# Feed-forward by a Strassen scheme of an encoder layer: a fourth block in front at the entry, weight sums one product ahead, loads in another order

## The chip, the cores and the metric

The program runs on one core of a Trainium2 chip. The time is the device time of one execution in microseconds (us); the comparisons use the median of several runs. Every number below that carries no other note comes from one profiled execution of the kernel before. The profile names the engines PE (TensorE, with PEld for its weight loads), DVE (VectorE), ACT (ScalarE), POOL (GpSimd) and SP (SyncE, whose only work here is to issue DMAs).

## The reference

Two request groups of 512 tokens of width 1024 go through one encoder layer in float32. Attention, Fourier mixing and cross-attention come first. The part that the change touches is the feed-forward:

```python
gu = jnp.einsum('bsd,dn->bsn', rmsnorm(x, ln_ffn_g), w_gate_up)   # D_FF = 2816
g, up = gu[..., :D_FF], gu[..., D_FF:]
return x + jnp.einsum('bsf,fd->bsd', jax.nn.silu(g) * up, w_down)
```

and after it a final `rmsnorm(x, final_norm_g)` gives the two outputs.

## The kernel before

Each float32 matmul is three matmuls: every operand is split into a rounded high part (ScalarE copies it to the fp32r type) and a low part (operand minus high part, by GpSimd or VectorE), and TensorE adds high x high, high x low and low x high (`three`, lines 1701 to 1703).

The feed-forward treats the two groups together as a 2 x 2 block product and uses a Strassen-Winograd scheme: seven products P1 to P7 of block sums take the place of eight.

The **gate-up stage** has NQ = 22 blocks q (gate and up in turn) with seven products each, 154 in all. `VISITS` gives their order; `product(v)` is one of them on TensorE, 12 matmuls of 512 columns. Its weights come from `gu_raw` (one block of 1 MB, two in turn) or, for P5, P6, P7 and P3, from `w_sum`, which `weight_sums(q)` fills with four VectorE operations. ScalarE rounds a weight tile into a ring of RING = 6 slots (`visit_hi`), GpSimd makes the low part (`visit_lo`). Before the loop in full order, the first AHEAD = 3 blocks have their P1 and P2 in front, since these need group 0 alone. Group 1 is normed meanwhile (`h3_tok`), transposed on TensorE into PSUM banks (`B1_BANK`), copied to `hf` by ScalarE, and the input sums for P5, P3, P6, P7 and P4 are made from `hf` by VectorE, rounded by ScalarE (`t_hi`) and given their low parts by VectorE (`t_low`) or GpSimd (`tile_lo`). P1's result is copied out of its bank by `p1_copy(q)` before P2 is added to it.

The **down stage** has seven products in the order P1, P2, P3, P5, P6, P7, P4 with CHUNKS = 11 tiles each, 77 tiles w = 11 i + c, and 12 matmuls a tile. A tile needs an activation block, stored in memory and loaded again to `a_raw` (four slots, `load_a(w)`), and a block of `w_down` in `wd`, where all 44 blocks have their own place (`load_wd(j, c)`; j = 0 is b11, 1 is b21, 2 is b22, 3 is b12). ScalarE rounds both (`down_hi`), GpSimd makes the low part of the activation (`down_lo`), VectorE that of the weight (`down_weight`). With two slots a tile the ring holds three tiles: tile w+3 is rounded when tile w has been multiplied. The four weight sums (b12-b11, b22-b12, b22-b11, b21-b22) are made in place by VectorE at the head of `down_weight` for P5, P6, P7 and P4, each just before ScalarE rounds it.

Each engine runs its instructions in the order written, and waits on counted semaphores stand between them; that order is by hand. SyncE's order in the down stage is the loop over w with `load_wd(i + 1, c)`, for (i, c) = divmod(w - 4, 11), ahead of `load_a(w)`, and `load_a(w)` waits until GpSimd has made the low part of tile w-4:

```python
if w >= 4:
    sp.wait_ge(w_ready.sem, w_ready.at(G, NV + w - 4 + 1))
sp.wait_ge(stored, 16 * 7 * (c + 1))
sp.dma_start(a_raw[:, w % 4, :], a_mem[SCRATCH[DOWN[i]], c]).then_inc(a_in[w % 4], 16)
```

`last_norm` and `last_root` norm the finished tokens of group 0 within P7 and those of group 1 after P4.

## Time and profile before

| | us |
|---|---|
| median of 3 runs | 1535.35 (1534.1 to 1535.95) |
| profiled execution, own time | 1536.23 |
| its span | 1534.4 |
| TensorE (PE) busy | 1415.9, 92% |
| VectorE (DVE) busy | 868.3, 57% |
| GpSimd (POOL) busy | 720.5, 47% |
| ScalarE (ACT) busy | 670.4, 44% |
| mean granted clock of TensorE | 0.974 of full |

The span is the time from the first to the last instruction; the execution's own time has 1.83 us more around it. Matmuls are pipelined: one of 512 columns is shown with 0.39 us, but the next starts 0.23 us after it at full clock, so busy time says where TensorE stands still and not how fast it works. The feed-forward begins near 813 us, and its down stage at 1265.91 us. The granted clock is given as a share of full speed in a stretch; its two levels are 2.4 GHz (1.0) and 1.2 GHz (0.5).

### The profile page before, as it was taken

To read this page: it belongs to the slowest core of one execution; us is meant where nothing else is said; L and a number is where in the kernel's file an instruction comes from. 1 tells how busy PE (TensorE), PEld (TensorE's weight loads), DVE (VectorE), ACT (ScalarE), POOL (GpSimd) and SP (SyncE) were. 2 spreads that over 40 slices of the span, in tenths; PEclk is the share of its full clock that TensorE was granted. 3 is DMA by queue.
4 is the path that set the end of the run, shared out by engine and by line. 5 is a ranking of instruction groups with operands and counts; after the bars stand their busy time and mean duration, and the time that the engine had idled before them with its cause. 6 is when DMAs were issued, how large, how long until landed. Compare 5 with 4: busy or idle time off the path is not lost. (4 is left out here: it accounts for less than half of the span.)

```text
span 1534.4 us, 19163 instructions
## 1 busy us (share of the span) xinstructions
PE 1415.9 (92%) x6928; PEld 1182.3 (77%) x6928; DVE 868.3 (57%) x1190; ACT 670.4 (44%) x1291; POOL 720.5 (47%) x584
## 2 busy tenths in 40 slices
PE   6998899999999988999998699999999997999767
PEld 4987678887889766888787488888888885886556
DVE  2557843224444695330636876666666654567886
ACT  4346855535325486553535423333333332434333
POOL 3443236841444432595145845555555542444452
PEclk9999999999999999999998899999999998999979
DMA  7311024522322200454152133233333337853213
GB/s 250 84 53 42 0 90 125 178 63 69 96 56 72 69 1 21 145 172 117 56 161 86 55 104 103 103 104 103 103 105 106 106 103 240 302 157 85 73 55 137
DMA packets 95641, 159.15 MB, mean 104 GB/s; under 512 B 8128, under 2 KB 40768, under 8 KB 95552
## 3 DMA queue, kind: packets, MB, share of 16 engines
q1 hardware_dynamic: 94976, 155.88, 31.7%
q10 hardware_dynamic: 576, 2.10, 0.4%
q8 instruction: 54, 0.88, 0.2%
q14 instruction: 35, 0.29, 0.1%
HBM read 129.37 MB, written 28.57 MB: 103 GB/s over the span
## 5 line engine op out<-in xcount | busy, mean ns | idle before, releaser
L622 POOL TENSOR_TENSOR w_lo<-w_raw,w_hi 128x512 fp32r<-128x512 f32 (+2 forms) x234 | 302.8, 1309 | 285.4 <-ACT w_hi L776 284.2
L776 ACT ACTIVATE w_hi<-w_raw 128x512 fp32r<-128x512 f32 (+2 forms) x234 | 139.1, 604 | 267.8 <-PE ps L1703 259.6
L1701 PE MATMUL ps<-h_hi_P,w_hi 128*128 128x512 f32 x616 | 241.9, 393 | 14.7 <-DVE gate L1556 10.8
L1702 PE MATMUL ps<-h_lo_P,w_hi 128*128 128x512 f32 x616 | 240.8, 391 | 0.0
L1703 PE MATMUL ps<-h_hi_P,w_lo 128*128 128x512 f32 x616 | 240.7, 391 | 0.0
L622 POOL TENSOR_TENSOR w_lo<-w_sum,w_hi 128x512 fp32r<-128x512 f32 x88 | 117.4, 1337 | 123.8 <-ACT w_hi L776 123.8
L622 POOL TENSOR_TENSOR w_lo<-a_raw,w_hi 128x512 fp32r<-128x512 f32 x77 | 102.3, 1329 | 149.9 <-ACT w_hi L776 149.9
L1701 PE MATMUL ps<-w_hi 128*128 128x512 f32 x308 | 126.3, 410 | 35.4 <-DVE w_lo L1174 24.3
L1701 PEld LDWEIGHTS ps<-h_hi_P,w_hi 128*128 128x128 f32 x616 | 116.4, 189 | 40.9 <-POOL w_lo L622 11.2
L1701 PE MATMUL ps<-w_hi,act_hi 128*128 128x512 f32 (+1 forms) x384 | 140.8, 367 | 1.6 <-issue 1.6
L1703 PE MATMUL ps<-w_hi,act_lo 128*128 128x512 f32 (+1 forms) x384 | 140.1, 365 | 0.0
L1702 PE MATMUL ps<-w_lo,act_hi 128*128 128x512 f32 (+1 forms) x384 | 140.1, 365 | 0.0
L1703 PEld LDWEIGHTS ps<-h_hi_P,w_lo 128*128 128x128 f32 x616 | 116.3, 189 | 24.5
L1702 PEld LDWEIGHTS ps<-h_lo_P,w_hi 128*128 128x128 f32 x616 | 116.5, 189 | 23.9
L1174 DVE TENSOR_TENSOR w_lo<-wd,w_hi 128x512 fp32r<-128x512 f32 x77 | 82.0, 1066 | 84.3 <-ACT w_hi L776 72.6
L1703 PE MATMUL ps<-w_hi,w_lo 128*128 128x512 f32 x308 | 123.2, 400 | 0.0
L1702 PE MATMUL ps<-w_lo,w_hi 128*128 128x512 f32 x308 | 123.1, 400 | 0.0
L622 POOL TENSOR_TENSOR w_lo<-gu_raw,w_hi 128x512 fp32r<-128x512 f32 x60 | 89.7, 1495 | 66.1 <-ACT w_hi L776 65.0
L776 ACT ACTIVATE w_hi<-w_sum 128x512 fp32r<-128x512 f32 x88 | 54.8, 626 | 123.0 <-PE ps L1703 79.3
L1701 PEld LDWEIGHTS ps<-w_hi 128*128 128x128 f32 x308 | 60.0, 195 | 59.5 <-issue 39.7
L776 ACT ACTIVATE w_hi<-wd 128x512 fp32r<-128x512 f32 x77 | 48.0, 623 | 84.9 <-DVE wd L1603 31.4
L776 ACT ACTIVATE w_hi<-a_raw 128x512 fp32r<-128x512 f32 x77 | 48.2, 626 | 82.0 <-PE ps L1703 66.8
(227 smaller groups left out, 3137.1 us busy)
## 6 DMA issues: line engine op xcount, KB each, us to landing
gu_raw<-in_w_gate_up SPq DMA_DIRECT2D x22, 1024.0 KB, 5.5
a_raw<-a_mem SPq DMA_DIRECT2D x77, 256.0 KB, 2.8
w_raw<-in_w_xkv SPq DMA_DIRECT2D x64, 256.0 KB, 3.0
a_mem<-down_sum SPq DMA_DIRECT2D x44, 256.0 KB, 2.6
wd<-in_w_down SPq DMA_DIRECT2D x44, 256.0 KB, 3.8
a_mem<-act_t SPq DMA_DIRECT2D x33, 256.0 KB, 2.1
w_raw<-in_w_out SPq DMA_DIRECT2D x32, 256.0 KB, 2.7
w_raw<-in_w_xq SPq DMA_DIRECT2D x32, 256.0 KB, 2.9
```

Source lines behind the costliest of these rows:

```text
L622: return nc.gpsimd.tensor_tensor(out, whole, hi.bitcast(F32), ALU.subtract)
L776: return nc.scalar.activation(out, in_, ACT.Copy)
L1174: return nc.vector.tensor_tensor(out, whole, hi.bitcast(F32), ALU.subtract)
L1701: nc.tensor.matmul(out, s_hi, m_hi, start=start, stop=False, skip_group_check=more)
L1702: nc.tensor.matmul(out, s_hi, m_lo, start=False, stop=False, skip_group_check=more)
L1703: return nc.tensor.matmul(out, s_lo, m_hi, start=False, stop=stop, skip_group_check=more)
```

## The change

At the entry, AHEAD becomes 4: P1 and P2 of block 3 join the front, in PSUM bank 7 (`bank_x`), with their weights loaded to slots 4 and 5 of `w_raw` (`early_raw`). The first sums of weights move ahead of group 1's norm. Four of the eight transposed banks of group 1 are no longer copied: ScalarE and VectorE read them from PSUM (`from_b22`). P3's and P7's low parts move from GpSimd to VectorE, P4's difference from VectorE to GpSimd, and product 5 now stands between the two halves of the transposes. In the down stage each weight sum is made one product earlier (b12-b11 in P3, and so on), and b21-b22 is made by GpSimd; a load of `wd` signals a ring of eight semaphores; SyncE's loop has w - 7 in the place of w - 4; `y_gain` is loaded at w = 44; the additions and norms of group 0 near the end are moved by some tiles. The diff, cut to its core:

```diff
-    AHEAD = 3
+    AHEAD = 4
+    EARLY = 2 * AHEAD
+    WD_RING = 8
-    VISITS = ([(q, "P1") for q in range(AHEAD)] + [(q, "P2") for q in range(AHEAD)]
+    VISITS = ([(q, "P1") for q in range(3)] + [(q, "P2") for q in range(3)] + [(3, "P1"), (3, "P2")]
...
-        B1_BANK = (3, 4, 5, 6, 7, 3, 4, 5)
+        B12_BANK = (3, 4, 5, 6)
+        B22_BANK = (4, 3, 5, 6)
+        def bank_x(q):
+            return 7 if q == 3 else BANK_X[q % 3]
+        DIFFS = {"P5": (1, 1), "P6": (5, 2), "P7": (6, 2)}
+        ROUNDS = {"P5": (1, 2), "P3": (2, 2), "P6": (9, 1), "P7": (13, 1), "P4": (17, 1)}
+        def early_raw(v):
+            return v if v < RING else v - 2
...
@@ SyncE
             spill(0)
             load_group(1)
+            first_tile(6)
+            first_tile(7)
             sp.wait_ge(psum_free.sem, psum_free.at(G, 0))
             spill(1)
...
-                if j >= 1:
-                    sp.wait_ge(wd_ready, (j - 1) * CHUNKS + c + 1)
+                if i >= WD_RING:
+                    sp.wait_ge(wd_in[i % WD_RING], i // WD_RING * 16)
...
             for w in range(4):
                 load_a(w)
                 load_wd(0, w)
-            store(CHUNKS - 1)
             for c in range(4, CHUNKS):
                 load_wd(0, c)
-            sp.wait_ge(visit_done, NV)
-            sp.dma_start(y_gain[:], final_norm_g.partition_broadcast(P)).then_inc(y_gain_in, 16)
-            sp.wait_ge(stored, 16 * 7 * CHUNKS)
-            for w in range(4, NW2):
-                i, c = divmod(w - 4, CHUNKS)
+            for w in range(4, 7):
+                load_a(w)
+            store(CHUNKS - 1)
+            for w in range(7, NW2):
+                i, c = divmod(w - 7, CHUNKS)
                 if i < 3:
                     load_wd(i + 1, c)
                 load_a(w)
...
+                if w == 4 * CHUNKS:
+                    sp.wait_ge(visit_done, NV)
+                    sp.dma_start(y_gain[:], final_norm_g.partition_broadcast(P)).then_inc(y_gain_in, 16)
@@ GpSimd
+                if f == 3:
+                    visit_lo(RING)
+            for n in range(RING + 1, RING + 4):
                 visit_lo(n)
+            pool.wait_ge(hf_ready, KD)
             for k in range(4):
-                tile_lo("P3", k, hf[:, 0, k, :], 4 + k + 1)
+                pool.wait_ge(t_diff, diff_count("P6", k))
+                nc.gpsimd.tensor_tensor(hf[:, 1, k, :], hf[:, 1, k, :], hf[:, 0, k, :],
+                                        ALU.subtract).then_inc(t4_diff, 1)
...
+                if i == 4:
+                    b21, b22 = wd[:, CHUNKS + c, :], wd[:, 2 * CHUNKS + c, :]
+                    pool.wait_ge(b22_diff, c + 1)
+                    nc.gpsimd.tensor_tensor(b21, b21, b22, ALU.subtract).then_inc(b21_diff, 1)
@@ ScalarE
+            for f in range(4):
+                first_hi(f)
 ...
+            for f in range(4, KD):
+                first_hi(f)
...
+            for k in range(4):
+                act.wait_ge(t_diff, diff_count("P5", k))
+                t_round("P5", k, hf[:, 3, k, :])
                 act.wait_ge(b1_full, 4 + k + 1)
+                t_round("P3", k, ps[:, B22_BANK[k], :])
             visit_hi(RING + 3)
             for k in range(4):
+                act.wait_ge(t_diff, diff_count("P6", k))
+                t_round("P6", k, hf[:, 0, k, :])
+            p1_copy(3)
             visit_hi(RING + 4)
@@ VectorE
+            for f in range(4):
+                first_lo(f)
             weight_sums(0)
+            invert(G, 0, T, T)
+            for t in range(T):
+                normed(h3_tok[:, t, :], x_res[:, T + t, :], T + t, gain3[:]).then_inc(h_ready.sem, 1)
+                if t == 0:
+                    for f in range(4, KD):
+                        first_lo(f)
...
+            def from_b22(k):
+                b22 = ps[:, B22_BANK[k], :]
+                dve.wait_ge(t_hi, round_count("P3", k))
+                dve.wait_ge(t_diff, diff_count("P5", k))
+                t_minus(hf[:, 0, k, :], b22, hf[:, 3, k, :])
+                t_minus(hf[:, 2, k, :], b22, hf[:, 2, k, :])
+                t_low("P3", k, b22)
+            from_b22(0)
+            t_low("P5", 0, hf[:, 3, 0, :])
+            t_low("P5", 1, hf[:, 3, 1, :])
+            t_low("P5", 2, hf[:, 3, 2, :])
+            from_b22(1)
+            t_low("P5", 3, hf[:, 3, 3, :])
+            from_b22(2)
+            from_b22(3)
             for k in range(4):
+                t_low("P6", k, hf[:, 0, k, :])
             for k in range(4):
+                t_low("P7", k, hf[:, 2, k, :])
...
             def down_weight(w):
+                if i == 2:
+                    b = 3 * CHUNKS + c
+                    dve.wait_ge(wd_in[b % WD_RING], 16 * (b // WD_RING + 1))
+                    nc.vector.tensor_tensor(b12, b12, b11, ALU.subtract).then_inc(b12_diff, 1)
                 if i == 3:
-                    dve.wait_ge(wd_in[c], 16 * 4)
-                    nc.vector.tensor_tensor(b12, b12, b11, ALU.subtract).then_inc(wd_summed, 1)
+                    dve.wait_ge(b12_diff, c + 1)
+                    nc.vector.tensor_tensor(b22, b22, b12, ALU.subtract).then_inc(b22_diff, 1)
                 if i == 4:
-                    nc.vector.tensor_tensor(b22, b22, b12, ALU.subtract).then_inc(wd_summed, 1)
-                if i == 5:
-                    nc.vector.tensor_tensor(b11, b22, b11, ALU.subtract).then_inc(wd_summed, 1)
-                if i == 6:
-                    nc.vector.tensor_tensor(b21, b21, b22, ALU.subtract).then_inc(wd_summed, 1)
+                    dve.wait_ge(b22_diff, c + 1)
+                    nc.vector.tensor_tensor(b11, b22, b11, ALU.subtract).then_inc(b11_diff, 1)
...
-            dve.wait_ge(y_gain_in, 16)
...
-                if i == 5 and c < 2:
-                    for t in (2 * c, 2 * c + 1):
+                if i == 5 and c < T:
+                    for t in (c,):
...
-                if i == 5 and 6 <= c < 6 + T:
-                    last_norm(c - 6)
+                if i == 6 and c == 0:
+                    dve.wait_ge(y_gain_in, 16)
+                if i == 6 and c < T:
+                    last_norm(c)
@@ TensorE
-            for v in range(4):
+            for v in range(5):
                 product(v)
             pe.wait_ge(h_ready.sem, h_ready.at(G, T))
+            for k in range(4):
+                second_group(k, B12_BANK[k])
+            product(5)
+            for k in range(4):
+                was = B12_BANK.index(B22_BANK[k])
+                pe.wait_ge(b1_copied, was + 1)
+                pe.wait_ge(t_diff, diff_count("P5", was))
+                second_group(4 + k, B22_BANK[k])
+            for v in range(6, NV):
                 product(v)
```

## Rows read from the trace of the kernel before

**Rows 1.** Stretch of the gate-up stage: length, busy us, instructions, clock, DMA share.

```profile
877.00:1249.00 372.00, 372.00 (x1643) 308.01 (x1642) 236.32 (x261) 116.37 (x196) 190.23 (x136) 1.00 0.31 104
```

**Rows 2.** The same view of down products P1, P3, P5, P6, P7, P4.

```profile
1265.91:1308.43 42.52, 32.54 (x134) 26.11 (x133) 19.23 (x18) 13.54 (x24) 13.29 (x10) 0.88 0.71 240
...
1338.35:1368.27 29.92, 29.92 (x134) 24.77 (x133) 17.82 (x19) 12.69 (x22) 14.23 (x11) 1.00 0.61 189
1368.27:1400.68 32.41, 31.57 (x134) 24.12 (x132) 25.42 (x26) 12.18 (x21) 13.12 (x11) 1.00 0.32 89
1400.68:1435.31 34.63, 32.75 (x132) 23.92 (x133) 25.95 (x23) 14.54 (x26) 14.56 (x12) 1.00 0.29 84
1435.31:1492.03 56.72, 36.69 (x133) 26.89 (x133) 46.52 (x46) 20.32 (x37) 31.83 (x21) 0.89 0.20 56
1492.03:1527.59 35.56, 32.86 (x132) 26.39 (x132) 23.28 (x28) 13.95 (x26) 10.70 (x9) 0.93 0.32 109
```

**Rows 3.** Timeline of TensorE at the entry: start, us, line, [idle before <-releaser].

```profile
813.54 3.68 PE L1772 MATMUL ps<-ident,h_tok 128*128 128x128 f32 x32 [0.88 <-DVE x_res L1295]
...
830.25 3.37 PE L2050 MATMUL ps<-ident,h_tok 128*128 128x128 f32 x20 [2.11 <-DVE h_tok L1193]
...
872.54 0.77 PE L1701 MATMUL ps<-h_hi_P,w_hi 128*128 128x512 f32 x1 [10.79 <-DVE gate L1556]
```

**Rows 4.** Busy times of one down tile after a long wait.

```profile
1284.49:1289.36 4.87, 4.87 (x12) 3.82 (x13) 3.03 (x2) 2.30 (x4) 2.88 (x2) 0.55 0.82 298
```

**Rows 5.** Timeline of VectorE at the entry.

```profile
814.84 4.88 DVE L1174 TENSOR_TENSOR h_lo_P<-ps,h_hi_P 128x512 fp32r<-128x512 f32 x8 [1.44 <-ACT h_hi_P L776]
...
823.45 6.75 DVE L1193 SCALAR_TENSOR_TENSOR h_tok<-x_res,stats,gain 128x1024 f32<-128x1024 f32 x4
...
856.14 6.82 DVE L1530 TENSOR_TENSOR hf<-hf 128x512 f32<-128x512 f32 x4
```

**Rows 6.** Timelines of four engines around tile 3 of down product P1.

```profile
1278.29 0.39 SPq L574 DMA_DIRECT2D a_raw<-a_mem  x1
1278.76 0.45 SPq L586 DMA_DIRECT2D wd<-in_w_down  x1
...
1283.65 0.69 DVE L1174 TENSOR_TENSOR w_lo<-wd,w_hi 128x512 fp32r<-128x512 f32 x1 [11.60 <-DMA y_gain<-in_final_norm_g]
...
1284.49 0.76 PE L1701 MATMUL ps<-w_hi 128*128 128x512 f32 x1 [9.29 <-DVE w_lo L1174]
...
1284.99 0.63 ACT L776 ACTIVATE w_hi<-a_raw 128x512 fp32r<-128x512 f32 x1 [15.01 <-DMA a_raw<-a_mem]
```

**Rows 7.** Timelines of GpSimd and VectorE at one tile of down product P5.

```profile
1397.35 1.29 POOL L622 TENSOR_TENSOR w_lo<-a_raw,w_hi 128x512 fp32r<-128x512 f32 x1 [1.81 <-ACT w_hi L776]
...
1397.39 1.79 DVE L1601 TENSOR_TENSOR wd<-wd 128x512 f32<-128x512 f32 x1
1399.88 0.69 DVE L1174 TENSOR_TENSOR w_lo<-wd,w_hi 128x512 fp32r<-128x512 f32 x1 [0.70 <-ACT w_hi L776]
```

**Rows 8.** Timelines from a tile's last matmul to its successor's low part.

```profile
1294.60 0.39 PE L1703 MATMUL ps<-w_hi,w_lo 128*128 128x512 f32 x1
...
1295.03 0.63 ACT L776 ACTIVATE w_hi<-a_raw 128x512 fp32r<-128x512 f32 x1 [1.57 <-PE ps L1703]
...
1295.73 1.29 POOL L622 TENSOR_TENSOR w_lo<-a_raw,w_hi 128x512 fp32r<-128x512 f32 x1 [1.43 <-ACT w_hi L776]
```

**Rows 9.** Landing of wd loads: median from 1338 to 1368 us; all 44.

```profile
wd<-in_w_down SPq DMA_DIRECT2D x10, 256.0 KB, 3.1
...
DMA to landing us min/median/max: 2.5/3.8/7.2
```

**Rows 10.** Timelines of TensorE and GpSimd in down products P7 and P4.

```profile
1452.39 1.74 POOL L766 TENSOR_TENSOR x_res<-x_res,u_t 128x512 f32<-128x512 f32 x1
...
1457.88 0.47 PE L1701 MATMUL ps<-w_hi 128*128 128x512 f32 x1 [3.47 <-DVE w_lo L1174]
...
1492.03 0.77 PE L1701 MATMUL ps<-w_hi 128*128 128x512 f32 x1 [5.83 <-DVE x_res L1656]
...
1519.14 0.47 PE L1701 MATMUL ps<-w_hi 128*128 128x512 f32 x1 [2.70 <-DVE w_lo L1174]
```

More of the change, by code:

```diff
@@ L347, in build @@
         b1_copied = sem("b1_copied")
-        t_added = sem("t_added")
+        t_diff = sem("t_diff")
+        t4_diff = sem("t4_diff")
         t_hi = sem("t_hi")
-        t_lo_dve = sem("t_lo_dve")
-        t_lo_pool = sem("t_lo_pool")
+        t_lo = {p: sem(f"t_lo_{p}") for p in ("P5", "P3", "P6", "P7", "P4")}
         w_summed = sem("w_summed")
@@ L366, in build @@
         a_in = [sem(f"a_in{r}") for r in range(4)]
-        wd_in = [sem(f"wd_in{c}") for c in range(CHUNKS)]
-        wd_summed = sem("wd_summed")
+        wd_in = [sem(f"wd_in{r}") for r in range(WD_RING)]
+        b12_diff = sem("b12_diff")
+        b22_diff = sem("b22_diff")
+        b11_diff = sem("b11_diff")
+        b21_diff = sem("b21_diff")
         wd_ready = sem("wd_ready")
@@ L602, in _ @@
                 load_a(w)
-                if i == 1 and c < T:
-                    sp.dma_start(x_res[:, c, :], x_mem[c]).then_inc(x_back[0], 16)
-                if i == 1 and c == T:
-                    sp.wait_ge(mult_done, 3 * CHUNKS)
-                if i == 1 and T < c <= 2 * T:
-                    sp.dma_start(x_res[:, c - 1, :], x_mem[c - 1]).then_inc(x_back[1], 16)
+                if w >= CHUNKS + 7:
+                    if w < CHUNKS + 7 + T:
+                        load_x(0, w - CHUNKS - 7)
+                    if w == CHUNKS + 7 + T:
+                        sp.wait_ge(mult_done, 3 * CHUNKS)
+                    if CHUNKS + 7 + T <= w < CHUNKS + 7 + 2 * T:
+                        load_x(1, w - CHUNKS - 7 - T)
+                if w == 4 * CHUNKS:
+                    sp.wait_ge(visit_done, NV)
+                    sp.dma_start(y_gain[:], final_norm_g.partition_broadcast(P)).then_inc(y_gain_in, 16)
             for i in range(G * T):
@@ L1023, in _, with first_hi @@
                 weights_hi(g, "xo1")
-            for f in range(KD):
+            def first_hi(f):
                 p, k = ("P1", "P2")[f // 4], f % 4
@@ L1106, in down_hi @@
                 if i < 3:
-                    act.wait_ge(wd_in[c], 16 * (i + 1))
+                    act.wait_ge(wd_in[w % WD_RING], 16 * (w // WD_RING + 1))
                 else:
-                    act.wait_ge(wd_summed, (i - 3) * CHUNKS + c + 1)
+                    act.wait_ge((b12_diff, b22_diff, b11_diff, b21_diff)[i - 3], c + 1)
                 copy(w_hi[:, (n + 1) % RING, :], wd_tile(i, c)).then_inc(w_hi_done.sem, 1)
-            for v in range(RING, NV):
+            for v in range(EARLY, NV):
                 q, p = VISITS[v]
@@ L1150, in _ @@
                             copy(u4_t[:, t, :], ps[:, t, :]).then_inc(p5_out, 1)
-                if i == 5 and 4 <= c < 4 + T:
-                    t = c - 4
+                if i == 5 and 6 <= c < 6 + T:
+                    t = c - 6
                     if t == 0:
@@ L1473, in _ @@
                 add_to_x(g, "xo1", 1)
-            for f in range(KD):
-                p, k = ("P1", "P2")[f // 4], f % 4
-                lo_out(G, f, NORM3 + f, h_lo[p][:, k, :], ps[:, NORM3 + f, :], h_hi[p][:, k, :])
-            dve.wait_ge(ffn_gain_in, 16)
-            invert(G, 0, T, T)
-            for t in range(T):
-                normed(h3_tok[:, t, :], x_res[:, T + t, :], T + t, gain3[:]).then_inc(h_ready.sem, 1)
             def weight_sums(q):
@@ L1500, in weight_sums, with first_lo, t_minus, t_low @@
                 nc.vector.tensor_tensor(s4, a12, s2, ALU.subtract).then_inc(w_summed, 1)
-            weight_sums(0)
-            def t_low(p, k, src, n):
-                dve.wait_ge(t_hi, n)
-                sub(h_lo[p][:, k, :], src, h_hi[p][:, k, :]).then_inc(t_lo_dve, 1)
+            def first_lo(f):
+                p, k = ("P1", "P2")[f // 4], f % 4
+                lo_out(G, f, NORM3 + f, h_lo[p][:, k, :], ps[:, NORM3 + f, :], h_hi[p][:, k, :])
+            for f in range(4):
+                first_lo(f)
+            weight_sums(0)
+            dve.wait_ge(ffn_gain_in, 16)
+            invert(G, 0, T, T)
[4 more added lines that the diff above has]
+                        first_lo(f)
+            def t_minus(out, whole, part):
+                nc.vector.tensor_tensor(out, whole, part, ALU.subtract).then_inc(t_diff, 1)
+            def t_low(p, k, src):
+                dve.wait_ge(t_hi, round_count(p, k))
+                sub(h_lo[p][:, k, :], src, h_hi[p][:, k, :]).then_inc(t_lo[p], 1)
+            dve.wait_ge(spilled[1], 16 * T)
             for k in range(4):
@@ L1549, in quarter @@
                 out = gate if q % 2 == 0 else act_t
-                if q % 2 == 0 and c == 0 and i == 3:
-                    dve.wait_ge(t_lo_dve, 8)
+                if q % 2 == 0 and c == 0:
+                    dve.wait_ge(t_lo["P5"], 4)
                 if q % 2 == 1 and c >= 1:
@@ L1580, in down_sums @@
                 if c == 0:
-                    dve.wait_ge(t_lo_pool, 12)
+                    dve.wait_ge(t_lo["P6"], 4)
                 dve.wait_ge(mult_done, 3 * c + 3)
@@ L1675, in _ @@
                                                 ALU.add).then_inc(u4_t_done, 1)
-                if i == 5 and 2 <= c < 4:
-                    for t in (2 * c - 4, 2 * c - 3):
+                if i == 5 and 1 <= c < 1 + T:
+                    for t in (c - 1,):
                         dve.wait_ge(u4_t_done, t + 1)
```

129 lines of the change are left out of this document (54 added, 75 removed).

## The prediction

> **What bounds the kernel now.** I read the profile in this order: the waits of TensorE over the whole span, its idle spots one by one in the timeline, the busy times of each engine product by product, and last the timeline of the other engines around each idle spot. TensorE is the bound nearly everywhere. From 877 to 1249 us it is busy for all 372 us at full clock [rows 1], and a product of the down stage that nothing disturbs takes 29.92 us for 11 tiles, 2.72 us a tile [rows 2]. So a change is worth what it takes out of, or puts into, TensorE's idle spots. Against 29.92 us the down products lose 12.6, 0, 0, 2.5, 4.7, 26.8 and 5.6 us in the order P1, P2, P3, P5, P6, P7, P4 (P2 behaves as the P3 shown) [rows 2]. The entry, from the first transposes of group 0 at 813.54 to product P4 of block 0 at 872.54, takes 59.0 us [rows 3]. Its work is ten products (27.2) and 64 transposes (some 7.4 at the 3.68 us of the first 32), so about 24.5 us are lost.
>
> The reader is to see two more things. First, the clock. After 9.29 us of idling the tile at 1284.49 took 4.87 us instead of 2.72, at a granted clock of 0.55, mostly the 1.2 GHz level: 2.15 us more [rows 4, 6]. Second, the port. A VectorE operation on two SBUF tensors takes 0.69 us alone and 1.79 us when a GpSimd operation of 1.29 us runs beside it; it ends about half a microsecond after that one [rows 7]. When both engines have a row of such work each pair takes 1.70 us (four in 6.82 us at 856.14), while eight that read PSUM beside GpSimd's work took 0.61 us each (4.88 us) [rows 5].
>
> **Down product P3: the step that decides.** In the new code VectorE computes b12-b11 for tile w = 22+c while P3 runs, one product earlier, and waits in down_weight(w) for the load of b12 (j=3, chunk c). SyncE issues that load in the loop step w = 29+c, since `divmod(w - 7, CHUNKS)` is (2, c) there. In front of it in that queue stands load_a(28+c), which waits until GpSimd has made the low part of tile 24+c, because a_raw has four slots. ScalarE can round tile 24+c only when tile 21+c has been multiplied, because the ring holds three tiles. So the weight that tile 22+c needs is requested only after tile 21+c ends. Before, the same load left at step 26+c and was needed for tile 33+c, so it was some twelve tiles early. Queued behind the new wait on VectorE is the low part of tile 22+c, and TensorE waits for that. No deadlock: each load depends on the tile before it alone. It happens again at each of the 11 tiles.
>
> One tile's chain, from its start: last matmul ends 2.88 us later (2.72, less the 0.23 between two matmuls' starts, and 0.39 for the last) [rows 8]; ScalarE starts 0.04 after that, GpSimd 0.70 after ScalarE, and GpSimd takes 1.29 [rows 8]; SyncE answers in 0.04, taken as ScalarE's answer, and the second of two DMAs starts 0.47 after the first [rows 6]; landing 3.1 us, the median of ten wd loads beside a_raw loads at P3 [rows 9]; VectorE wakes in 0.05 (my estimate), the sum 0.61 (0.69 and overlapping the next by 0.08, an estimate from rows 5) and the low part 0.69 [rows 7]; TensorE starts 0.15 after VectorE ends [rows 6]. Sum 10.02; less 2.72, TensorE idles 7.30 us a tile. After idling for 9.29, 10.79 and 5.83 us the first matmul took 0.76 or 0.77 us, after 3.47 us once only 0.47 [rows 3, 6, 10]. I take 2.15 us a tile. P3 loses 11 x (7.30 + 2.15) = 104.0 us. Bounds: landing 2.5 us (the least of all 44) and no fall of the clock, 11 x 6.70 = 74; landing 3.8 (their median) and all 12 matmuls at the low level, 2.4 us, 11 x 10.4 = 114.
>
> The Trainium skill (DMA: Bandwidth & Descriptors, Anatomy of one DMA) puts a load at a fixed 2.0 us plus bytes over 436 GB/s, fitted on the software path: an estimate of 2.6 us for 256 KB, by which the loss would be 5.5 us smaller. The trace's median beside other loads is 3.1 us, and I keep that.
>
> **Down product P1.** Before, TensorE stood 9.29 us in front of tile 3: VectorE waited for y_gain, which landed for 1283.65, and a_raw of tile 4, issued behind the stores at 1278.29, was there only at 1284.99 [rows 6]. In the new order y_gain comes at step 44 and is first wanted in P4; the seven further wd loads, and a_raw 4 to 6 go ahead of the last stores. a_raw 4 to 6 wait only for the low parts of tiles 0 to 2, which exist before TensorE reaches its second tile of the stage, and so land some three tiles early. Tile 7's load now follows the stores, no later than tile 4's did at 1278.29, lands by 1284.99 even at that row's 6.7 us, and is wanted three tiles after tile 4 was. Behind load_a(6) the first store waits some 2 us more; the later ones wait for VectorE's last down sums anyway, so this is hidden. Gain 9.29 + 2.15 = 11.4 and 0.1 of restart, 11.5; about 1 us stays at tile 2, whose low part comes after those down sums. Bounds 9 and 12.6.
>
> **P5, P6, P7, P4.** P5 (b22 made early, and b12 already there): ScalarE no longer waits for the sum. Before, the chain sum 1.79, rounding, low part 0.69 made 3.10 us a tile [rows 7]. Port use is 1.29 + 2 x 0.5 = 2.3 us a tile, under 2.72: gain 2.5 (bounds 0, if a wait remains, and 2.5). In P6, for eight tiles, GpSimd has its low part and b21-b22 (2 x 1.25, 1.29 less the overlap) while VectorE has two operations: pairs of 1.70, about 3.45 us a tile. Then GpSimd's additions to x_res for P7 (two a tile over four tiles, 1.74 us contended) meet VectorE's additions, now one at a time [rows 10], so port use of 5.3, 5.3, 4.8 and 4.3 us a tile (GpSimd's 3 x 1.25, VectorE's three, three, two and one). I add up the port's demand over the 17 tiles from 44 to 60, 8 x 3.45 + 3 x 3.0 + 2.3 + 2.9 and the four just named: 61.5 us against 46.2 of multiplying; about 2.8 us is covered by the three tiles of lead, and 0.7 comes at the hand-over to P4, whose bank waits for VectorE. P6 and P7 lose 13.2 instead of 31.5: gain 18.3. Bounds: 7 (twice the port time lost, the clock falling once more) and 28 (all hidden but 3). P4 lost 5.64 us: the slow clock after the 5.83 us wait, the wait of 2.70 for the last tiles' weights [rows 10], and 0.8 of small spots. The first goes, and 0.25 of the last: gain 2.4. The norms that move here (1.2 us of port time beside 1.8, over four tiles) exceed 2.72 by 0.3 us a tile, which the lead covers; uncovered they'd cost 1.2 us.
>
> By the Trainium skill (GPSIMD Engine Reference, Specifications) GpSimd shares its SBUF interfaces with VectorE operations that have two SBUF inputs. The rows of contention agree. If the two didn't share, GpSimd's 2.58 us and VectorE's 1.2 would both fit into 2.72, and P6 and P7 would lose some 12 us less; the rule is against moving b21 to GpSimd.
>
> **Entry.** Sums for block 0 move ahead of the norm: four operations from 817.3 (814.84 and four low parts), contended with GpSimd's hf additions, to 822.8. ScalarE rounds the second four banks after the root, so VectorE's low parts of these follow the first norm. Three norms then meet the other hf additions: about 2.1 us each (before, two of four met them and all four took 6.75). h3_tok is ready at about 833.1 instead of 830.2 [rows 5]. TensorE covers this with one more product (five before the wait) and idles 2.4 us as before. The copies from PSUM drop by four and the wait inside the transposes is filled by product 5. New wait: (3, P2), product 7, needs p1_copy(3), which ScalarE does only after all four roundings of P6. The fourth needs VectorE's from_b22(3), near 850.4, with three PSUM operations a chunk (0.61 each) and P5's low parts between. So TensorE, ready at 844.8, stands till about 851.6: 6.8 us. Behind it P7's low parts (VectorE now) and P4's (GpSimd) finish by 862, before TensorE comes to them; weight_sums(1) is done by 864.6 and the 10.79 us in front of P4(0) [rows 3] shrink to about 1. P4(0) starts at 868.2 instead of 872.54 with two more products (5.4) done and with about 1.3 us less of slow clock: 4.3 + 5.4 + 1.3, gain 11. These are read off by stepping the new order through these durations, so the bounds are wide: 24.5 (all that is lost) and -3 (the new wait grows by what the old one gives back). The two SyncE loads put ahead of spill(1) wait for tiles 4 and 5 of the ring, rounded about when the last transposes begin, so the spill starts 1 to 2 us later; it is first wanted some 20 us on: nothing. The same number of products and transposes runs, and blocks 1 to 3 have five products between weight sums as blocks 1 and 2 had, without a stall after 877 [rows 1]: nothing.
>
> **Sum.** 104.0 - 11.0 - 11.5 - 2.5 - 18.3 - 2.4 = +58.3 us. The profiled execution took 1536.23 us (span 1534.4 and 1.83 around it), 0.9 over the median of 1535.35. Median after: 1593.65, 1594 us.
>
> **Rivals.** (a) The load isn't late: something lets SyncE reach step 29+c three tiles or more before VectorE wants the block, and P3 keeps 29.92 us. For it: at P3 wd loads came in the rhythm of the tiles and no wait for them stands in the profile. Against: then they were twelve tiles early, and each link of the chain is a wait in the code. It decides below a lead of about 7 us; then only the gains remain, 1535.35 - 45.7 = 1490. 6%. (b) The late load is there, but TensorE keeps the full level through stops of 7 us, as after 3.47 us: 58.3 - 23.7 = +34.6, 1570. Against: three of three stops over 5.8 us. 12%. (c) The code doesn't do what it says after P3 either: the port holds P6 and P7 at their old time and landing goes to 3.8 us: 58.3 + 18.3 + 7.7, 1620. For it: the 1.70 us pairs. 9%. (d) The entry's new wait is the worse one, gain -3 instead of 11: 1608. 8%. The forecast itself: 65%.
>
> About 0.2% (3 us) is what a measurement of this kernel can tell from no change. Slower 93%, faster 6% (case a), same 1%. Range: 1570 to 1614, which takes in (b) and (d) and leaves out (a) and most of (c).
>
> **What would show it.** In P3 of the new trace: eleven gaps of about 7 us in front of a matmul, VectorE's wd sum released by the DMA of wd each time, granted clock near 0.5 in the tiles, and the product at about 134 us. P1 at about 31 us, P5 at 30, P6 with P7 at 73. In the entry a gap of several us in front of (3, P2) ended by ScalarE's copy to p1. The forecast is wrong if wd loads for b12 land before VectorE asks for them.

## The result and the profile after

The changed kernel takes 1590.39 us (median of 4 runs, 1589.43 to 1590.69) against 1534.82 for the kernel before on the same chip: a ratio of 1.036, interval [1.0342, 1.0378]. It is 3.6% slower; the forecast was 1594, range 1570 to 1614. The profiled execution took 1590.46 us, its span 1588.7, at a mean clock of 0.956.

Busy times of the seven down products in the changed kernel, P1, P2, P3, P5, P6, P7, P4, answering to [rows 2]: stretch, length, then busy us and instructions of PE, PEld, DVE, ACT and POOL, the granted clock, the DMA share and GB/s.

```profile
1252.82:1283.72 30.90, 30.21 (x133) 24.70 (x132) 19.11 (x18) 13.56 (x24) 13.28 (x10) 1.00 0.71 230
1283.72:1313.64 29.92, 29.92 (x133) 24.59 (x131) 12.30 (x10) 13.32 (x24) 14.22 (x11) 1.00 0.89 322
1313.64:1444.99 131.35, 56.63 (x133) 40.64 (x133) 21.01 (x33) 12.66 (x22) 13.90 (x11) 0.64 0.16 51
1444.99:1475.40 30.41, 30.41 (x133) 25.10 (x132) 22.60 (x24) 14.09 (x25) 14.66 (x11) 0.98 0.34 104
1475.40:1507.73 32.33, 31.01 (x134) 24.35 (x132) 30.83 (x21) 13.34 (x24) 29.99 (x19) 1.00 0.29 82
1507.73:1547.04 39.31, 33.40 (x133) 25.32 (x133) 32.65 (x26) 19.92 (x37) 37.15 (x23) 0.96 0.29 82
1547.04:1581.81 34.77, 32.06 (x132) 25.76 (x132) 24.36 (x27) 13.93 (x27) 12.85 (x9) 0.95 0.33 118
```

Six of the seven are as long as before or shorter. The third is 101.4 us longer, at a clock of 0.64 and with the DMA engines nearly empty (0.16): no engine is busy there, and the waits below show that they stand in a ring. Where the 54 us come from, in the profiled executions:

| | before | after | difference | forecast |
|---|---|---|---|---|
| down stage starts (entry) | 1265.91 | 1252.82 | -13.1 | -11.0 |
| P1 | 42.52 | 30.90 | -11.6 | -11.5 |
| P2 and P3 | 59.84 | 161.27 | +101.4 | +104.0 |
| P5 | 32.41 | 30.41 | -2.0 | -2.5 |
| P6 and P7 | 91.35 | 71.64 | -19.7 | -18.3 |
| P4 | 35.56 | 34.77 | -0.8 | -2.4 |
| sum | | | +54.2 | +58.3 |
| span | 1534.4 | 1588.7 | +54.3 | |

The 59.84 us of before are the P3 of [rows 2] and this P2:

```profile
1308.43:1338.35 29.92, 29.92 (x134) 24.77 (x133) 14.98 (x13) 13.29 (x24) 14.22 (x11) 1.00 0.94 332
```

One turn of the ring, from the timelines of all engines around tile 25 in the changed kernel (start, us, engine, line, [idle before <-releaser]; SPq is SyncE's queue):

```profile
1344.47 0.76 PE L1761 MATMUL ps<-w_hi 128*128 128x512 f32 x1 [6.63 <-DVE w_lo L1220]
...
1349.97 0.63 ACT L811 ACTIVATE w_hi<-a_raw 128x512 fp32r<-128x512 f32 x1 [10.93 <-PE ps L1763]
...
1350.68 1.26 POOL L654 TENSOR_TENSOR w_lo<-a_raw,w_hi 128x512 fp32r<-128x512 f32 x1 [10.82 <-ACT w_hi L811]
1351.97 0.32 SPq L601 DMA_DIRECT2D a_raw<-a_mem  x1
1352.38 0.38 SPq L612 DMA_DIRECT2D wd<-in_w_down  x1
1355.30 0.69 DVE L1658 TENSOR_TENSOR wd<-wd 128x512 f32<-128x512 f32 x1 [10.97 <-DMA wd<-in_w_down]
1355.91 0.68 DVE L1220 TENSOR_TENSOR w_lo<-wd,w_hi 128x512 fp32r<-128x512 f32 x1
1356.74 0.76 PE L1761 MATMUL ps<-w_hi 128*128 128x512 f32 x1 [6.81 <-DVE w_lo L1220]
```

Read it upwards: TensorE is released by VectorE's low part, that by the sum in front of it, the sum by a load of `wd`; in SyncE's queue that load stands behind the load of `a_raw`, which is released by GpSimd's low part, that by ScalarE, and ScalarE by TensorE's tile before. All engines wait about 11 us in turn. The waits in P3 of the changed kernel (us in total, times, longest), and its `wd` loads there (count, KB each, median us to landing):

```profile
DVE wd L1658 <- DMA wd<-in_w_down: 114.7, 11, 11.4
ACT w_hi L811 <- PE ps L1763: 109.3, 11, 11.5
POOL w_lo L654 <- ACT w_hi L811: 108.0, 11, 11.4
```
```profile
wd<-in_w_down SPq DMA_DIRECT2D x12, 256.0 KB, 2.9
```

TensorE's two longest idle spots in the entry of the changed kernel, where before 10.79 us stood in front of P4(0) [rows 3]; P4(0) is product P4 of block 0:

```profile
848.72 0.77 PE L1761 MATMUL ps<-h_hi_P,w_hi 128*128 128x512 f32 x1 [6.95 <-ACT p L811]
...
866.49 0.47 PE L1761 MATMUL ps<-h_hi_P,w_hi 128*128 128x512 f32 x1 [2.35 <-issue]
```

### The profile page after: what moved, and what is told of

Same layout as the page of the kernel before. It is cut to its first block and busy times, and to the rows that moved or that the text cites. A ratio compares the mean times of both kernels' runs of the same rounds, so it can differ in the third digit from the quotient of the medians.

```text
span 1588.7 us, 19169 instructions
## 1 busy us (share of the span) xinstructions
PE 1428.1 (90%) x6928; PEld 1192.4 (75%) x6928; DVE 851.5 (54%) x1183; ACT 668.5 (42%) x1287; POOL 739.2 (47%) x591
## 5 line engine op out<-in xcount | busy, mean ns | idle before, releaser
L1761 PE MATMUL ps<-w_hi 128*128 128x512 f32 x308 | 133.6, 434 | 85.3 <-DVE w_lo L1220 75.9
L654 POOL TENSOR_TENSOR w_lo<-a_raw,w_hi 128x512 fp32r<-128x512 f32 x77 | 109.2, 1420 | 191.5 <-ACT w_hi L811 191.5
L1761 PEld LDWEIGHTS ps<-w_hi 128*128 128x128 f32 x308 | 64.4, 209 | 110.0 <-issue 87.7
L1762 PE MATMUL ps<-w_lo,w_hi 128*128 128x512 f32 x308 | 130.6, 424 | 0.0
L1763 PE MATMUL ps<-w_hi,w_lo 128*128 128x512 f32 x308 | 130.3, 423 | 0.0
L1220 DVE TENSOR_TENSOR w_lo<-wd,w_hi 128x512 fp32r<-128x512 f32 x77 | 99.1, 1293 | 44.3 <-ACT w_hi L811 44.3
L1761 PEld LDWEIGHTS ps<-w_hi,act_hi 128*128 128x128 f32 x384 | 72.1, 188 | 12.3 <-issue 2.4
```

Source lines behind the costliest of these rows:

```text
L654: return nc.gpsimd.tensor_tensor(out, whole, hi.bitcast(F32), ALU.subtract)
L1220: return nc.vector.tensor_tensor(out, whole, hi.bitcast(F32), ALU.subtract)
L1761: nc.tensor.matmul(out, s_hi, m_hi, start=start, stop=False, skip_group_check=more)
L1762: nc.tensor.matmul(out, s_hi, m_lo, start=False, stop=False, skip_group_check=more)
L1763: return nc.tensor.matmul(out, s_lo, m_hi, start=False, stop=stop, skip_group_check=more)
```

## The experiments

Each kernel is the changed one with the edit shown. "SyncE's index" is the number subtracted from w in its loop.

**How late the load is: index w - 6, w - 5, w - 4.**

```diff
-                i, c = divmod(w - 7, CHUNKS)
-                if i < 3:
-                    load_wd(i + 1, c)
+                for n in (range(8 - D) if w == 7 else (w - D,)):    # D = 6, 5, 4
+                    i, c = divmod(n, CHUNKS)
+                    if i < 3:
+                        load_wd(i + 1, c)
                 load_a(w)
```

> The changed kernel, with every wd load one tile earlier in SyncE's loop (w - 6 in the place of w - 7). Theory (late load): the load of b12 that tile 22+c needs is now asked for after tile 20+c, so two tiles run in each chain of 10.1 us: no wait for tile 23, 25, ..., 4.6 us in front of tiles 22, 24, ..., 32, six times, 28 us, and up to 2.15 us of slow clock after each; time 1517 to 1530. Rival 1 (a fixed lateness at each tile): each of the 11 waits shrinks by one tile's 2.72, to 4.6 us, 51 us in all and the slow clock of 24 stays: 1564. Rival 2 (VectorE's added work in P3 is the cost, not the load): unchanged, 1590.

> The changed kernel with w - 5 in SyncE's loop. Theory: three tiles run in each chain of 10.1 us; waits of 1.9 us in front of tiles 22, 25, 28 and 31 only, 8 us, no fall of the clock: 1497. Rival 1: 11 waits of 1.9 us, 21 us: 1510. Rival 2: 1590.

> The changed kernel with w - 4 in SyncE's loop, the order of the loads that the kernel before had. Theory: the load is asked for after tile 18+c and four tiles take 10.9 us, longer than the chain, so P3 takes 29.92 us and all else stays: 1590.4 less 101.4 = 1489. Rival 1: the same. Rival 2: 1590. Against the kernel before this is the gain of everything else in the change, 46 us, 3.0%.

| index | us | P2 and P3 | waits of VectorE for `wd` in P3 |
|---|---|---|---|
| w - 7 (changed kernel) | 1590.39 | 161.3 | 11, 114.7 us |
| w - 6 | 1523.4 (one run) | 98.5 | 11, 52.8 us |
| w - 5 | 1497.91 (one run) | 72.0 | 9, 27.3 us |
| w - 4 | 1494.18, ratio 0.9735 [0.9719, 0.9751] | 66.3 | 6, 16.6 us |

Two of TensorE's first matmuls after a wait, in the kernel with w - 6:

```profile
1316.34 0.77 PE L1762 MATMUL ps<-w_hi 128*128 128x512 f32 x1 [4.72 <-issue]
...
1328.29 0.77 PE L1762 MATMUL ps<-w_hi 128*128 128x512 f32 x1 [4.02 <-DVE w_lo L1221]
```

What to see: tile 23 between them has no wait. With one step less of lateness the ring closes every second tile (waits in front of tiles 22, 24, ... 32 of 3.97 to 4.72 us), and P3, with the wait in front of its first tile, falls from 131 to 69 us. A port that was the bound would not halve with the index, and slower loads weren't there: in P3 of the changed kernel they landed in 2.9 us, against 3.1 before [rows 9]. That settles the cause: the load is issued too late by the order of SyncE's queue.

The other two were not as expected. With w - 5 the time came out within 1 us of the 1497, but not by the waits that were named: 3.46 us stands in front of tile 22 with a slow tile behind it, and six waits of at most 1.00 us follow; the 66.3 us of w - 4, too, are 6.5 more than the 59.84 of before, and its median is 5 us over the 1489 expected. The index of the kernel before isn't early enough, because VectorE wants the block one product earlier than it did, and in P2 loads land late. SyncE issued the load for tile 22 at 1306.94, and VectorE's sum began 6.8 us later; TensorE stood 3.26 us. From w - 4:

```profile
1306.94 0.38 SPq L612 DMA_DIRECT2D wd<-in_w_down  x1
...
1313.71 0.99 DVE L1659 TENSOR_TENSOR wd<-wd 128x512 f32<-128x512 f32 x1 [7.13 <-DMA wd<-in_w_down]
```

From 1290 to 1303 us its DMA engines are busy to 0.99 at 352 GB/s, with loads of `x_res` of 512 KB each among those of `wd`; the kernel before had them there too, but wanted no block of b12 so soon.

**The load really early.** Two loads of `wd` a step for P2's and P3's blocks, then b12 eight tiles ahead.

```diff
-                i, c = divmod(w - 7, CHUNKS)
-                if i < 3:
-                    load_wd(i + 1, c)
+                if w < 7 + CHUNKS:
+                    load_wd(1 + (2 * (w - 7)) // CHUNKS, (2 * (w - 7)) % CHUNKS)
+                    load_wd(1 + (2 * (w - 7) + 1) // CHUNKS, (2 * (w - 7) + 1) % CHUNKS)
+                elif w < 7 + 2 * CHUNKS:
+                    load_wd(3, w - 7 - CHUNKS)
```

> The loads of w_down blocks: two a step from step 7 to step 17 (the blocks of P2 and P3's source), then one a step for b12 from step 18, so that each block of b12 is asked for about eight tiles before VectorE wants it, and in front of the x_res loads. Run with w-4 in the index, P2 and P3 together still took 66.3 us against 59.84 in the kernel before, with a wait of 3.3 us at tile 22 and slow clock after it. Theory (all of that is still the lateness of the load): P2 and P3 back to 59.9 us, no DMA wait of VectorE above 0.3 us there, median 1494.2 - 6.4 = 1488 us. Rival 1 (the remainder is VectorE's sum for b12 in P3 beside GpSimd's low parts, or loads crowding each other): P2 and P3 stay at 66 us and the median at 1494.

Measured 1486.25 us (1485.32 to 1488.31), ratio to before 0.9687 [0.9671, 0.9704]. P2 and P3 of this kernel:

```profile
1281.83:1311.75 29.92, 29.92 (x134) 24.77 (x132) 16.24 (x15) 13.32 (x24) 14.26 (x11) 1.00 0.93 330
1311.75:1341.67 29.92, 29.92 (x134) 24.77 (x132) 23.66 (x28) 12.73 (x22) 14.77 (x11) 1.00 0.42 122
```

Both are free of any loss, though P2 moves 330 GB/s. So VectorE's sums in P3 cost nothing, and the whole 101 us are lateness, with the slow clock that follows each wait. With it gone, the rest of the change is worth 48 us.

**The entry alone.** The kernel before with the entry's part of the change: in the diff, all of it ahead of the down stage's code (AHEAD, VISITS, the banks, `first_tile`, `from_b22`, TensorE's new order), and none of `wd`, `load_wd`, `down_weight` and the norms.

> The kernel before with the entry's part of the change alone (order of the first eight products, sums read from PSUM, who makes which low part); the whole down stage and its loads are those of the kernel before. Theory (the entry's gain is its own, and the changed kernel's down stage started 13.1 us earlier because of it): down stage starts at 1252 to 1253 us instead of 1265.91, its seven products as before within 0.5 us each, median 1534.8 - 13.1 = 1521.7. Rival (part of the 13.1 us comes from the down stage's earlier loads or is given back by them): gain under 9 us, or P1's wait in front of tile 3 grows by over 2 us.

1521.59 us (1520.95 to 1523.25), ratio 0.9914 [0.9899, 0.9929]; the down stage starts at 1251.40 (14.5 us earlier, of which 1.2 lie ahead of the first transposes), P1 takes 42.34, P6 34.63 and P7 56.70 as before. The gain of the entry is its own, and the down stage's gains are not a gift of the entry.

**Two edits in the entry**, on top of the early loads. First the copy to p1, which ends the new wait of 6.95 us:

```diff
             visit_hi(RING + 3)
+            p1_copy(3)
             for k in range(4):
                 act.wait_ge(t_diff, diff_count("P6", k))
                 t_round("P6", k, hf[:, 0, k, :])
-            p1_copy(3)
```

> As the one before, and in the entry ScalarE's copy of (3,P1) to p1 goes ahead of the four roundings for P6 instead of behind them. Theory (in the entry the chain that ends last runs over VectorE: low parts to 859.0, weight_sums(1) to 863.5 us, and TensorE's wait of 6.95 us in front of (3,P2) only takes the place of one at P4(0) or P6(1)): the wait in front of (3,P2) shrinks to 1 us or less, a wait of 5 to 7 us appears later in the entry, P4(0) starts within 1 us of 866.5, gain 0 to 1 us. Rival (TensorE's own line is the bound): the whole 6.95 us and the slow clock after it go, gain 7 to 9 us, P4(0) at about 858.

1490.23 us (1488.12 to 1491.04), ratio to before 0.9707 [0.9691, 0.9723]: no gain, rather a loss: 4.0 us by the medians. In TensorE's timeline of this kernel the wait has become seven:

```profile
842.17 0.47 PE L1763 MATMUL ps<-h_hi_P,w_hi 128*128 128x512 f32 x1 [0.78 <-ACT p L813]
...
853.09 0.50 PE L1763 MATMUL ps<-h_hi_P,w_hi 128*128 128x512 f32 x1 [0.43 <-DVE h_lo_P L1222]
...
866.29 0.77 PE L1763 MATMUL ps<-h_hi_P,w_hi 128*128 128x512 f32 x1 [5.48 <-issue]
```

P4(0) starts 52.93 us after the first transposes, against 52.76 with the copy late: nothing gained, as the theory had it. What the theory missed is the clock: this time P4(0) comes behind 5.48 us of idling and starts at 0.77, and the stretch from there to the down stage is 2.7 us longer, with 13 matmuls at the low clock where the kernel with the early loads has none. Another 1.55 us of the difference lies ahead of the first transposes (813.36 against 811.81), where the two kernels are the same; over all kernels here that start lies between 811.63 and 813.72, so differences of 2 us between kernels can be of this kind. Removing a wait that another one backs up moved the idle time to where it costs more.

The other wait is VectorE's: the weight sums of block 1 go behind block 0's first quarters.

```diff
-            weight_sums(1)
             for q in range(NQ):
                 add_u2(q)
...
                 quarter(q, "P7", 3, u4, u4_done, BANK_V, c22_done)
...
+                if q == 0:
+                    weight_sums(1)
```

> As the one before, and in VectorE's order the weight sums of block 1 (4.6 us) go behind the first elementwise quarters of block 0 instead of in front. Theory (VectorE's chain sets the end of the entry): P4(0) can start at about 862 us and P6 of block 1 at about 866, gain 3 to 4 us over the kernel before it. Rival (order within VectorE doesn't matter, since P6 of block 1 waits for the sums anyway, or GpSimd's low parts of block 1 come later): gain under 1 us or a loss, with a wait in front of (1,P6).

1483.24 us (1482.16 to 1487.61), ratio to before 0.9664 [0.9648, 0.968]. P4(0) comes 49.31 us after the first transposes, 3.6 earlier, and the wait in front of it is 1.86:

```profile
862.67 0.77 PE L1764 MATMUL ps<-h_hi_P,w_hi 128*128 128x512 f32 x1 [1.86 <-issue]
```

That confirms the chain over VectorE. Against the early loads alone the gain of both edits is 3.0 us by the medians, with intervals that overlap. The profiled execution, the slowest of the four, shows only 0.6 from the first transposes to the down stage (438.54 us against 439.13): the clock fell behind this wait too, for 14 matmuls, which gave 2.86 of the 3.45 us back. In the combined kernel below it fell for six, and 2.1 us are left (437.04). The weight sums alone, without the copy, were not tried.

**Who makes b21-b22.** First with VectorE making it inline, just before P4's tiles are rounded, as the kernel before has it (the expectation below says P6; it is P4's tiles that it stands in front of):

```diff
@@ GpSimd
-                if i == 4:
-                    b21, b22 = wd[:, CHUNKS + c, :], wd[:, 2 * CHUNKS + c, :]
-                    pool.wait_ge(b22_diff, c + 1)
-                    nc.gpsimd.tensor_tensor(b21, b21, b22, ALU.subtract).then_inc(b21_diff, 1)
@@ VectorE, down_weight(w)
+                if i == 6:
+                    dve.wait_ge(b22_diff, c + 1)
+                    nc.vector.tensor_tensor(b21, b21, b22, ALU.subtract).then_inc(b21_diff, 1)
```

> As the first of these four, but b21-b22 for P4 of the down stage is made by VectorE in P6 (as the kernel before has it) instead of by GpSimd. Theory (P6 at 32.33 us is bound by the shared port at 3.40 us a tile, two pairs of 1.70): with one GpSimd operation a tile and three of VectorE the port use is 1.29+3x0.6 = 3.1 us a tile or less, P6 at 31 us or less and P7, which inherits the lag, 2 to 3 us shorter; together gain 3 to 5 us. Rival (moving b21 to GpSimd was what brought the gain in P6 and P7): P6 and P7 together go from 71.6 us towards the 91.4 of the kernel before, median 1500 or more.

1491.98 us (1490.96 to 1492.17), ratio to before 0.9721 [0.9705, 0.9737]: slower by 5.7, though P6 and P7 gain 5.2. P6, P7 and P4 of this kernel:

```profile
1373.58:1403.50 29.92, 29.92 (x133) 24.78 (x132) 20.47 (x22) 13.29 (x24) 14.27 (x11) 1.00 0.32 97
1403.50:1440.08 36.58, 31.27 (x133) 24.31 (x132) 29.82 (x28) 19.77 (x36) 29.86 (x19) 1.00 0.31 81
1440.08:1483.52 43.44, 33.37 (x132) 25.49 (x132) 31.35 (x36) 14.11 (x27) 11.54 (x9) 0.92 0.27 94
```

P6 is free once GpSimd has one operation a tile, so the pairs on the port were its bound. (In the profiled executions 2.0 us of the loss lie ahead of the down stage, which this edit doesn't touch.) P4 pays 8.7 us: the inline sum puts rounding behind it, beside the norms, at 4.2 us a tile, and ends in a wait of 6.24 us. Neither the theory nor the rival spoke of P4. So the sum was placed anew, on VectorE but in P6, two products ahead of P4:

```diff
                     nc.vector.tensor_tensor(b11, b22, b11, ALU.subtract).then_inc(b11_diff, 1)
+                    nc.vector.tensor_tensor(b21, b21, b22, ALU.subtract).then_inc(b21_diff, 1)
```

> The early loads (1486.25 us) with one difference: b21-b22 is made by VectorE right behind b22-b11 while P6 runs, one product ahead, instead of by GpSimd. Theory (P6 is bound by pairs on the shared port, two of 1.70 us a tile): one pair of 1.70 and two further VectorE operations of 0.61 make 2.92 us a tile, which the three tiles of lead nearly cover: P6 30 to 31 us instead of 32.34, P7 37 to 38 instead of 39.35, P4 unchanged; together 3.5 to 4.5 us less, median 1482. Rival (VectorE's own row of work is the bound, not the port): P6 at 32.3 us or more, no gain.

1481.36 us (1480.18 to 1482.41), ratio to before 0.9647 [0.9633, 0.9662], 4.9 us under the early loads:

```profile
1373.65:1404.22 30.57, 30.54 (x134) 24.54 (x132) 29.44 (x31) 13.29 (x24) 16.30 (x11) 1.00 0.35 95
1404.22:1440.33 36.11, 31.25 (x134) 24.31 (x132) 27.07 (x25) 19.78 (x37) 28.94 (x19) 1.00 0.31 82
1440.33:1473.47 33.14, 30.43 (x132) 24.59 (x132) 24.35 (x27) 13.88 (x27) 12.83 (x9) 1.00 0.36 124
```

VectorE has nearly the same busy time in P6 as with the sum on GpSimd (29.44 for 30.83 us), with ten operations more. What went is the contention. P6 and P7 are 5.0 us shorter by this. The 1.6 us less in P4 are not the edit's: they are the clock, which stayed full behind the wait of 2.70 us this time (see the last section).

**GpSimd's additions to x_res.** Four of the eight move out of P7.

```diff
                                             ALU.add).then_inc(x22_half, 1)
+                if i == 6 and 2 <= c < 2 + T:
+                    t = c - 2
                     nc.gpsimd.tensor_tensor(x_res[:, T + t, 0:BANK], x_res[:, T + t, 0:BANK], u2_t[:, t, :],
                                             ALU.add).then_inc(x21_half, 1)
```

> The early loads (1486.25 us) with one difference: GpSimd's four additions of u2 to the left half of x_res go from P7 (tiles 59 to 62) to P4, one a tile, where GpSimd waits 1.3 us a tile for ScalarE. Theory (P7's gaps are port demand of 5.3, 5.3, 4.8 and 4.3 us at four tiles, of which each such addition is 1.29 to 1.70): P7 39.35 less 5 to 6.5 us, 33 to 34 us, P4 within 0.5 us of 34.77, median 1480.5. Rival (VectorE's additions one at a time set P7's pace): P7 still above 37 us. Third: the norms in P4 collide with the moved additions and P4 grows by more than 2 us, so that the gain is under 4.

1488.3 us (1487.28 to 1488.99), ratio to before 0.9692 [0.9677, 0.9707]: no gain (these runs and those of the early loads are from two chips, on which the kernel before took 1535.04 and 1534.15). P7 took 38.27 us (1.1 less), P4 36.05 (1.3 more). The theory fell, and the first rival holds: by the timelines of both kernels VectorE stands in a row of 1.70 us operations until tile 61 whether or not GpSimd has four more behind it. Then the two edits together, with those of the entry:

> The early loads, the copy to p1 and the weight sums of block 1 in their new places in the entry, b21-b22 on VectorE and the four additions in P4. Theory (the parts are independent, as they lie in different stages or share one port whose demand adds up): P6 and P7 together 60 to 63 us instead of 71.7, entry 0.6 to 3 us shorter than with the early loads alone; 1486.25 - 10 - 2 = 1474 us. Rival (the port's demand moved into P4 returns there): 1480 or more.

1478.64 us (1477.34 to 1479.9), ratio to before 0.9632 [0.9619, 0.9646]; 1474 was expected, and 1480 or more by the rival. P7 in this kernel:

```profile
1400.83:1432.52 31.69, 30.63 (x134) 24.46 (x132) 26.57 (x25) 19.80 (x37) 23.63 (x15) 1.00 0.35 93
```

P6 and P7 take 62.3 us, inside the 60 to 63 expected: with b21 on VectorE, GpSimd's row ends P7 (in the kernel before this edit the waits at tiles 62 to 64 are on GpSimd's low part), and now moving the additions brings 4.4 us. Alone it brought 1.1. Of the 4.6 us that didn't come, P4 has 1.4: it takes 36.18 us, and the wait in front of the last three tiles is 4.10 us instead of 2.70, ended by GpSimd's low part. The rest isn't accounted for; the profiled execution is 1.3 us under the median.

**A better place for them**, between P7's additions and P4's norms:

```diff
-                if i == 6 and 2 <= c < 2 + T:
-                    t = c - 2
+                if i == 5 and 6 <= c < 6 + T:
+                    t = c - 6
```

> As the combined kernel (1478.64 us), but GpSimd's four additions of u2 to the left half of x_res go to tiles 63 to 66, behind the additions of P7 and ahead of the norms of P4, one a tile, where its profile shows GpSimd waiting 1.4 us a tile for ScalarE. Theory (the 1.4 us that P4 grew by, 36.18 us against 34.77, and its wait of 4.10 us in place of 2.70 for the last weights, came from those additions meeting the norms on the port): P7 stays at 31.7 us (to 32.3), P4 goes back to 34.8 us or, where the clock doesn't fall after the wait of 2.70 us, to 33.1; median 1475.5 to 1477.3. Rival (any place for them costs the same, since port demand adds up wherever it lies): P7 or P4 longer by 1.4 us or more, median 1478.6.

1476.03 us (1475.89 to 1477.3), ratio to before 0.9612 [0.9599, 0.9625], the fastest version here, 60 us under the kernel before in the runs beside it (1536.08). The intervals of the last two kernels overlap. The wait in front of the last three tiles is back at 2.70, P7 31.55; but P4 is 35.73 us and not 34.8, since the additions now keep GpSimd in its row up to the norms (the first three norms took 2.12 to 2.14 us each beside it, where in the combined kernel they took 1.28). A third of the return is shown, and of the 2.6 us between the medians the profiled down stages show 0.6.

## Why the prediction was right, step by step

The sum came out 4.1 us under the forecast of +58.3. The terms missed by -2.6, -2.1, -0.1, +0.5, -1.4 and +1.6 us in the order below; P5's and P4's cancel a part of the others, and that part, 2.1 us, is luck.

**P3, the late load (+104.0, measured +101.4).** The mechanism is the one forecast, link by link, eleven times. Two sizes were off, in opposite directions. The idle spots sum to 74.7 us (7.20 to 6.67 each). The forecast's 7.30 is counted from where the next matmul could have started, 0.16 us before the last one ends, so it answers to 7.14 in these rows; the mean is 6.79, since the load landed in 2.9 us (the median in P3) and not 3.1, and GpSimd's low part, the gap between the two DMAs and the rest were each a few hundredths shorter. (The 0.05 us for VectorE to wake had no row; the time from the load's issue to the sum's start, 2.92 us in the turn shown, contains it.) That makes 0.35 us a tile too much. The rest, (101.4 - 74.7)/11 = 2.43 us a tile, is the clock and the restart, and in these rows' terms the forecast had 2.15 + 0.16 = 2.31: 0.12 too little, as it read one tile with ten slow matmuls [rows 4], and here seven to nine and twelve took turns, the tiles coming 11.2 to 11.6 and 12.3 us apart. Together that is the 2.6 us, to rounding. By the fit of the Trainium skill (DMA: Bandwidth & Descriptors, Anatomy of one DMA) the landing would have been 2.6 us, an estimate; the 2.9 measured lies between it and the rows, nearer to the rows.

Rival (a), the load in time, fell by the eleven waits. It had been excluded only by reading SyncE's index against VectorE's; the kernels with w - 6 and w - 5 show how much hangs on that reading, 67 us on the first step and 25 on the second. Rival (b), the clock staying full, fell: the first matmul behind each of the eleven waits took 0.76 or 0.77 us.

**Entry (-11.0, measured -13.1).** The new wait in front of (3, P2) was forecast at 6.8 us and is 6.95, ended by ScalarE's copy as said. P4(0) was forecast for 868.2 and started at 866.49; its wait is 2.35 us and, unlike the one before, leaves the clock full. Together that is the 2 us. The forecast treated the new wait as the entry's cost. The run that removed it shows that it didn't set the end of the entry: VectorE's row (low parts, weight sums, quarters) sets the start of P4(0). Rival (d) fell with it.

**P1 (-11.5, measured -11.6)** and **P5 (-2.5, measured -2.0).** As worked out; the 0.5 left in P5 is the slow clock of its first tile, inherited from P3.

**P6 and P7 (-18.3, measured -19.7).** The port's demand was added up at 3.45 us a tile for P6; the tiles that it binds come 3.40 us apart. GpSimd and VectorE in P6 of the changed kernel:

```profile
1493.96 1.74 POOL L796 TENSOR_TENSOR wd<-wd 128x512 f32<-128x512 f32 x1
1495.66 1.74 POOL L654 TENSOR_TENSOR w_lo<-a_raw,w_hi 128x512 fp32r<-128x512 f32 x1
```
```profile
1494.47 1.77 DVE L1664 TENSOR_TENSOR wd<-wd 128x512 f32<-128x512 f32 x1
1496.17 1.78 DVE L1220 TENSOR_TENSOR w_lo<-wd,w_hi 128x512 fp32r<-128x512 f32 x1
```

Each engine starts an operation every 1.70 us, half a microsecond apart; two a tile make 3.40. The rule of the Trainium skill (GPSIMD Engine Reference, Specifications) that the two share their SBUF interfaces is borne out by the run that took b21-b22 off GpSimd: P6 went from 32.34 to 29.92. Rival (c) fell.

For P7 the size was met and the mechanism only in part, so there is luck in the term. The forecast added up the use of the port by both engines. The runs show that the engine whose row ends last decides: with four of GpSimd's additions gone, at least 4 x 1.25 us of that sum, P7 was 1.1 us shorter, because VectorE's row of 1.70 us operations stayed. Nor did the forecast have the slow clock of tile 61, six matmuls behind a wait of 2.07 us. It seems to have cost nothing: in the kernel with both edits in the entry that tile kept full clock, and P7 took 39.35 us all the same.

**P4 (-2.4, measured -0.8).** The slow clock at its start went, as said. The forecast's term missed one at its end: the wait of 2.70 us for the last tiles' weights stayed, and the tile behind it took 4.41 us, where before it took 2.72 (the last section has more on this outcome, which could have gone either way).

## What to carry to other kernels

When a consumer is moved one stage ahead, move its load by as much, and count the lead in the producer's queue: what stands in front of the load there, and what that waits for. A lead that falls below zero makes a ring through all engines, and its whole length becomes the time of every tile (11.9 us in place of 2.72); two steps of the index were worth 92 us here. Before removing a wait, look for the one that stands behind it, and read which engine's row ends last: the four additions gave 1.1 us alone and 4.4 once the other row was shorter, and the earlier copy to p1 gave nothing alone. Placing a load by the step of the loop isn't enough either: where the DMA engines were busy to 0.99 it took 6.8 us instead of 2.9.

## What was not expected of the hardware

The same wait of 2.70 us in front of the last three tiles left TensorE at full clock in some kernels and not in others. The tile behind it, in the kernel before, in the changed one, and in the one with early loads, with a first matmul of 0.47, 0.47 and 0.77 us [rows 10 has the first]:

```profile
1519.14:1521.86 2.72, 2.72 (x12) 2.24 (x13) 0.36 (x1) 0.00 (x0) 0.00 (x0) 1.00 0.00 0
```
```profile
1571.77:1576.18 4.41, 4.41 (x12) 3.50 (x13) 0.56 (x1) 0.00 (x0) 0.00 (x0) 0.61 0.00 0
```
```profile
1468.01:1472.42 4.41, 4.41 (x13) 3.54 (x13) 0.50 (x1) 0.00 (x0) 0.00 (x0) 0.62 0.00 0
```

The kernel with b21 on VectorE kept 1.00 behind the same wait (its P4 of 33.14 us). Of the profiled executions with this wait of 2.70 us, one for each kernel, five kept full clock behind it (before, the entry alone, w - 6, w - 5, b21 on VectorE two products ahead) and six did not. The length of the wait doesn't tell it: in the entry P4(0) started at full clock after 2.35 us and at the low one after 1.86, and in the kernel before, of two waits in P7, 3.47 us left the clock full (the one that the prediction names [rows 10]), and 3.46 us, one tile later, did not:

```profile
1464.35 0.77 PE L1701 MATMUL ps<-w_hi 128*128 128x512 f32 x1 [3.46 <-DVE w_lo L1174]
```

Behind every wait of 3.97 us and more, from the entry on, the clock was low. The 1.6 us between the two outcomes (P4 of 33.14 and 34.77 us) is of the size of several of the gains sought here. Why the clock fell in one and not in the other was not tried and stays open.

Unlike the clock, the shared port was the same in each timeline read here: 1.70 us for a pair in a row of such pairs, with VectorE's operations that read PSUM beside GpSimd at 0.6 us (two in 1.27 us).
